# Final sums of the samples read, scaled and stored by SP on 128 partitions; empty groups without semaphore signals

**Trace summary.** One profiled execution on the slowest core, in us unless ns is written; L12 is line 12 of the kernel. 1 busy time (PEld: TensorE's weight loads), 2 busy tenths in 40 slices (PEclk: granted clock), 3 DMA queues, 4 the chain that ended last, 5 costly groups with the idle time before them and its releaser, 6 DMA issues. The chain is left out here.

```text
span 2514.2 us, 27705 instructions
## 1 busy us (share of the span) xinstructions
PE 2240.9 (89%) x7615; PEld 1121.0 (45%) x7616; DVE 852.5 (34%) x1969; ACT 550.3 (22%) x1061; POOL 286.1 (11%) x460
## 2 busy tenths in 40 slices
PE   4996999998895778999999849999999999999993
PEld 1343555444452444555554424444444444444441
DVE  4575642036541233445466431111111111111211
ACT  3410101235531322333322201111111111111111
POOL 0001011000001000000021121111111111111211
PEclk8998999999997777999999969999999999999997
DMA  9152131333547424222163245675658789687962
GB/s 378 71 214 48 57 86 48 140 101 99 169 144 242 158 108 174 67 78 85 61 233 131 81 163 156 216 275 170 211 190 326 260 329 343 206 307 278 323 200 59
DMA packets 106523, 438.90 MB, mean 175 GB/s; under 512 B 14955, under 2 KB 53579, under 8 KB 85883
## 3 DMA queue, kind: packets, MB, share of 16 engines
q1 hardware_dynamic: 76160, 309.46, 32.9%
q0 software_dynamic: 26160, 113.16, 16.5%
q10 hardware_dynamic: 4112, 15.14, 1.5%
HBM read 356.39 MB, written 83.10 MB: 175 GB/s over the span
## 5 line engine op out<-in xcount | busy, mean ns | idle before, releaser
L2410 PE MATMUL bank<-arena 128*128 128x512 f32 x1120 | 492.8, 596 | 14.6 <-issue 14.5
L2098 PE MATMUL bank<-arena 128*128 128x512 f32 (+1 forms) x960 | 358.3, 533 | 9.6 <-ACTq L1003 9.6
L2410 PEld LDWEIGHTS bank<-arena 128*128 128x128 f32 x1120 | 212.4, 190 | 291.0 <-issue 291.0
L2326 PE MATMUL bank<-arena 128*128 128x512 f32 (+1 forms) x544 | 267.8, 626 | 0.0
L2438 PE MATMUL bank<-arena 128*128 128x512 f32 x560 | 250.4, 600 | 9.0 <-issue 8.8
L2098 PEld LDWEIGHTS bank<-arena 128*128 128x128 f32 x960 | 168.5, 191 | 193.5 <-issue 192.8
L1990 DVE COPY arena<-bank 128x512 f32<-128x512 f32 x50 | 34.6, 693 | 549.1 <-PE bank L2425 549.1
L2438 PEld LDWEIGHTS bank<-arena 128*128 128x128 f32 x560 | 103.6, 190 | 133.0 <-issue 129.9
L2326 PEld LDWEIGHTS bank<-arena 128*128 128x128 f32 (+1 forms) x544 | 97.5, 195 | 88.4 <-issue 87.9
L2249 PE MATMUL bank<-arena 128*128 128x64 f32 x568 | 95.6, 302 | 31.1 <-DVEq L1733 17.3
L2198 PE MATMUL bank<-arena 128*128 128x512 f32 (+1 forms) x272 | 121.6, 600 | 0.0
(11 more groups left out here) (453 smaller groups left out, 2502.5 us busy)
## 6 DMA issues: line engine op xcount, KB each, us to landing
arena<-wg SPq DMA_DIRECT2D x32, 2048.0 KB
arena<-wu SPq DMA_DIRECT2D x32, 2048.0 KB, 15.1
arena<-wd SPq DMA_DIRECT2D x32, 2048.0 KB, 8.4
arena<-mod_w SPq DMA_DIRECT2D x12, 2048.0 KB, 18.1
z_d<-arena ACTq DMA_DIRECT2D x12, 1056.0 KB, 6.6
arena<-z_d POOLq DMA_DIRECT2D x10, 1056.0 KB, 8.3
arena<-kc POOLq DMA_DIRECT2D x8, 1280.0 KB, 7.6
arena<-vc POOLq DMA_DIRECT2D x8, 1280.0 KB, 8.1
```

The lines of the kernel that those rows point to most:

```text
L2098: ins = mm(bank[n % 2][:, 0:w], wz[:, i % 3, k, :], hT[:, k, t0:t0 + w], start=(k == 0), stop=(k == KT - 1))
L2326: ins = mm(bank[5 + q][0:r], l, wo[:, k, 512 * q:512 * q + 512], start=(k == 0), stop=(k == KT - 1))
L2410: ins = mm(bank[bk][:, :], xgT[:, s, k, :], m[w][:, k, :], start=(k == 0), stop=(k == KT - 1))
```

**Starting point.**

| | before |
|---|---|
| median of 3 runs | 2518.93 us (2513.8 to 2521.7) |
| profiled execution: its time, its span | 2515.9 us, 2514.2 us |
| busy share: PE, DVE, ACT, POOL | 89%, 34%, 22%, 11% |
| granted TensorE clock, mean | 0.933 of full speed |
| DVE product of 128x512 (line 2000), mean | 691 ns |
| POOL's indirect adds (line 916) | 50, mean 1586 ns |
| DVE idle before its first pass over the sums | 21.97 us |

**Computes.**

```python
def _moe(h, p):
    ...
    def expert_block(args):
        ids, e = args
        xb = h_pad[ids]
        return (jax.nn.silu(xb @ wg[e]) * (xb @ wu[e])) @ wd[e]

    out = lax.map(expert_block, (slot_tok.reshape(n_blk, MOE_BLK), blk_e))
    y = jnp.zeros((T + 1, D), f32).at[slot_tok].add(out.reshape(-1, D).astype(f32) * slot_w[:, None])
    return y[:T].reshape(Bn, L, D)
...
    x = x + (g2 * _moe(h2, p)).astype(dt)
```

**Patch.** SP takes over the last load and store from POOL. It waits for the last addition directly behind its own weight loads. The 64 rows of 1024 are cut in halves of 512, which lie on partitions 0 to 63 and 64 to 127, so each transfer becomes two and VectorE's two passes go over 128x512 in place of 64x1024. The gate rows and residual rows are laid out in the same way ahead of the experts. The `Else` with its semaphore signals is gone from the groups of TensorE, VectorE and ScalarE.

```diff
--- before.py
+++ after.py
@@ -217,6 +217,8 @@
         v1 = take(4096).rearrange("p (b c) -> p b c", b=16)
         v2 = take(4096).rearrange("p (b c) -> p b c", b=16)
         grow_s = take(3072, m_at).rearrange("p (n d) -> p n d", n=3)
+        fin = take(1536, m_at).rearrange("p (n d) -> p n d", n=3)
+        halves = [(h, slice(64 * h, 64 * h + 64), slice(512 * h, 512 * h + 512)) for h in range(2)]
         mixl = take(2 * 768).rearrange("p (n k t) -> p n k t", n=2, k=6)
         ma = take(2 * 528).rearrange("p (n q h c) -> p n q h c", n=2, q=2, h=4)
         od = take(2 * 256).rearrange("p (n c) -> p n c", n=2)
@@ -456,21 +458,15 @@
                 eng.wait_ge(S(name), before)
                 eng.sem_inc(S(name), n)
 
-        def groups(eng, body, signals=None):
+        def groups(eng, body):
 
 
             body(0)
             with eng.Fori(1, LAST) as it:
                 with eng.If(entry(eng, used, it * 2) > 0):
                     body(it)
-                if signals is not None:
-                    with eng.Else():
-                        skipped(eng, signals(it))
             with eng.If(entry(eng, used, LAST * 2) > 0):
                 body(LAST)
-            if signals is not None:
-                with eng.Else():
-                    skipped(eng, signals(LAST))
 
 
         block = ctx.enter_context(nc.Block())
@@ -685,8 +681,10 @@
                 sp.dma_start(g2p, mod_d[0:1, 5 * D:6 * D].broadcast_to([P, D])).then_inc(S("ld_g2"), 16)
                 sp.wait_ge(S("b7_free"), B7["l", NT - 1] + 1)
                 weights_of(1, None)
-                sp.dma_start(grow_s[0:64, 0], O["y"][TP:T]).then_inc(S("ld_fin"), 16)
-                sample_rows(grow_s[0:64, 1], 5, "ld_fin")
+                for h, rr, c in halves:
+                    sp.dma_start(fin[rr, 0], O["y"][TP:T, c]).then_inc(S("ld_fin"), 16)
+                    g2 = mod_d[1:9, 5 * D + 512 * h:5 * D + 512 * h + 512]
+                    sp.dma_start(fin[rr, 1], g2.unsqueeze(1).broadcast_to([NB, NS, 512])).then_inc(S("ld_fin"), 16)
 
             def moe(step):
                 sp.wait_ge(S("route_done"), 1)
@@ -695,6 +693,13 @@
                 for name in ("wg", "wu", "wd"):
                     for s in range(2):
                         sp.wait_ge(S(f"ld_{name}{s}"), 16 * NE // 2)
+                sp.wait_ge(S("acc"), entry(sp, nadd, 0, 32, 16 * NPAIR))
+                for h, rr, c in halves:
+                    sp.dma_start(fin[rr, 2], O["y"][T + P:T + P + 64, c]).then_inc(S("ld_sums"), 16)
+                sp.wait_ge(S("y_fin"), 1)
+                for h, rr, c in halves:
+                    sp.dma_start(O["y"][TP:T, c], fin[rr, 2]).then_inc(S("st_fin"), 16)
+                sp.wait_ge(S("st_fin"), 32)
 
             run({"mod": mod, "modp": modp, "z": z, "wq": wq, "qkv": qkv, "qkt": qkt, "tabl": tabl, "tabs": tab, "ldq": ldq, "bar": bar,
                  "ao": att_out, "so": smp_out, "ma": row_att, "mx": row_in, "xt": row_x, "st": row_out, "grow": grows,
@@ -937,16 +942,10 @@
                 for n in range(2):
                     gather(n + 2, n)
                 groups(pool, body)
-                landed, read = entry(pool, nadd, 0, 32, 16 * NPAIR), entry(pool, ngat, 0, 32, 16 * (LAST + 2))
+                read = entry(pool, ngat, 0, 32, 16 * (LAST + 2))
                 for s in range(2):
                     pool.wait_ge(S(f"ld_xg{s}"), read)
                     pool.sem_inc(S("xg_turn"), 1)
-                pool.wait_ge(S("acc"), landed)
-                pool.sem_inc(S("xg_turn"), 1)
-                pool.dma_start(grow_s[0:64, 2], O["y"][T + P:T + P + 64]).then_inc(S("ld_sums"), 16)
-                pool.wait_ge(S("y_fin"), 1)
-                pool.dma_start(O["y"][TP:T], grow_s[0:64, 2]).then_inc(S("st_fin"), 16)
-                pool.wait_ge(S("st_fin"), 16)
 
             run({"gluo": gluo, "Ac": conv, "Aw": decay, "As": scan, "B": sconv, "outA": outA, "s5prep": s5prep, "s5c": s5_out, "gluy": gluy, "outAn": out, "outBn": out, "outCn": out,
                  "bar": bar, "smp": smp, "rinit": rinit, "sc": scatter, "moe": moe})
@@ -1301,7 +1300,7 @@
                 silu(0)
                 xt_half(1, 1)
                 act.wait_ge(S("ld_g2"), 16)
-                groups(act, body, lambda it: [("silu", it * 2 + 1, 2), ("xtA", it * 2 + 2, 2), ("yA", it * 2, 2)])
+                groups(act, body)
 
             run({"mod": mod, "s5par": s5par, "norm1": norm1, "z": z, "A": lru, "Aw": decay, "s5c": s5_out, "gluy": gluy,
                  "glu": glu, "sqA": out_sq, "sqB": out_sq, "sqC": out_sq, "outA": out, "outB": out, "outC": out, "qkv": qkv, "qkn": qkn,
@@ -2018,11 +2017,11 @@
                 xt_half(0, 0)
                 hidden(0)
                 xt_half(1, 1)
-                groups(dve, body, lambda it: [("hT_ready", it * 2, 2), ("xtV", it * 2 + 2, 2), ("h_ready2", it * 2 + 1, 2), ("yV", it * 2, 2), ("yH", it * 2, 2)])
-                dve.wait_ge(S("ld_fin"), 16 * 2)
-                dve.wait_ge(S("ld_sums"), 16)
-                link(TT(grow_s[0:64, 2], grow_s[0:64, 2], grow_s[0:64, 1], ALU.mult))
-                link(TT(grow_s[0:64, 2], grow_s[0:64, 2], grow_s[0:64, 0], ALU.add))
+                groups(dve, body)
+                dve.wait_ge(S("ld_fin"), 16 * 4)
+                dve.wait_ge(S("ld_sums"), 32)
+                link(TT(fin[:, 2], fin[:, 2], fin[:, 1], ALU.mult))
+                link(TT(fin[:, 2], fin[:, 2], fin[:, 0], ALU.add))
                 dve.sem_inc(S("y_fin"), 1)
 
             run({"modp": modp, "s5par": s5par, "norm1": norm1, "Ac": conv, "Ap": lru, "As": scan, "B": sconv, "s5tab": s5tab,
@@ -2455,8 +2454,7 @@
                 turn(0, 0, 16)
                 choose(up, 0, 0, ("g_mm", "u_mm"))
                 turn(1, 1, 16)
-                groups(pe, body, lambda it: [("g_mm", it * 2 + 2, 2), ("u_mm", it * 2 + 2, 2), ("hT_mm", it * 2, 2), ("xT_mm", it * 4 + 4, 4),
-                                             ("y_mm", it * 2 + 1, 2)])
+                groups(pe, body)
 
             run({"modp": modp, "norm1": norm1, "z": z, "A": lru, "s5prep": s5prep, "s5a": s5_in, "s5b": s5_turn, "s5c": s5_out,
                  "glu": glu, "outA": out, "outB": out, "outC": out, "qkv": qkv, "qkt": qkt, "bar": barrier(pe),
```

**Predicted.** TensorE was taken to set the pace through the experts, with the change acting behind it. The tail's terms summed to a store landing at 2499.6 against 2508.2 us, 8.6 us earlier; forecast 2509.5 us, range 2503 to 2516.

**Effect.** The edit hardly moved the run time (-0.42%).

| | before | after |
|---|---|---|
| median | 2517.64 us (2509.43 to 2522.69, 21 runs) | 2506.18 us (2499.3 to 2511.45, 21 runs) |
| ratio | 1 | 0.9958, 95% interval 0.9949 to 0.9967 |
| span of the profiled execution | 2514.2 us | 2503.7 us |
| issue of the last scatter-add | 2485.38 us | 2486.59 us |
| from there to the end of the span | 28.8 us | 17.1 us |

A forecast was written before the change was run, and what follows sets the result against it.

The forecast's parts named there:

- SP's earlier start and shorter steps: Kernel's end: the 6.4 us between landing and load go, less 0.6 us; passes shrink from 1.22 to about 0.69 us.
- When the store has landed: Last store, after the experts: lands at 2499.6 us with SP issuing it, against 2508.2 before, 8.6 us earlier.
- That POOL does not bind again: Kernel's end: POOL is through its groups before 2497.93 us, so it does not set the end again.
- the 6.0 us behind the store stay: From the last store's landing to the end of the span: 6.0 us, left as they are.
- That the signals are off the path: Empty groups' signals: dropping them does not touch the end's path, as VectorE idles 22 us before its first pass.
- The way to a slower time: SP's transfers as long as its slowest small ones, branches costing TensorE 0.1 us per 25 used groups: 2521 us; slower 0.04.

**Why the prediction held, and which of its steps did not.**

**The main cause, and how much of it was named.** The end of the kernel had been one chain on POOL: it walked through the empty groups, then loaded the samples' sums, waited for VectorE, stored, and drained, a closing instruction of 5.6 us. The change takes load and store off it, so POOL starts its drain 11.4 us after the issue of the last scatter-add in place of 23.0, and in both kernels the end comes 5.7 to 5.8 us behind that start. With SP doing the last load and store and nothing else changed, partitions and signals as before, the kernel ran at 0.9962 of the time before (0.9947 to 0.9977), against 0.9958 (0.9949 to 0.9967) for the whole change; the stretch from the last scatter-add's issue to the end went from 28.8 to 17.4 us, and to 17.1 us with everything. Removing the signals alone gave 0.9994 (0.9981 to 1.0008). The two smaller parts add nothing that the times show. The prediction named the move of this tail to SP as the source of the gain. It put the gain down to SP's earlier start and shorter steps, and POOL's drain had no place in it.

**The time.** 2509.5 us was forecast with a gain of 8.6 us, the median is 2506.18, within 2503 to 2516, and the gain is 10.6 us by the ratio and 11.7 us by that stretch. (8.6 us below the 2518.93 us on record would be 2510.3; the forecast gives no working for the difference. Over 21 runs the median before is 2517.64.) The terms, forecast and measured:

| stretch, behind the last add's issue | forecast, before to after | measured, before to after |
|---|---|---|
| to the issue of the load | 12.6 to 6.7 us (0.6 of it for wake-up and issues) | 12.6 to 5.7 us |
| issue of the load to the first pass | 4.6 to 3.2 us | 4.6 to 3.6 us |
| first pass to issue of the store | 2.8 to 1.7 us | 2.8 to 1.5 us |
| store's issue until its engine drains | 2.9 to 2.6 us | 3.1 to 3.1 us |
| from there to the end | 6.0 to 6.0 us | 5.8 to 3.2 us |

**When the store has landed: right in mechanism, near in size.** The engine that stores is through 9.1 us earlier (23.0 to 13.9 us), against 8.6 forecast. The last add landed 5.7 us after its issue, not 6.2, and SP's load was out 20 ns later. VectorE's passes went from 1.22 to 0.69 us as estimated. The store was put at 2.0 us, with no working for the 0.3 above the 1.7 us of the stores that it was taken from; it measured 2.3.

**That POOL does not bind again, and that the 6.0 us behind the store stay: wrong on both counts.** Those 6 us were no fixed cost of ending. 5.6 of them are the drain at the close of POOL's program. After the change POOL drains while SP loads and stores, and it ends last: POOL at 2503.5, SP at 2500.5, end 2503.7. So the stretch behind the store fell by 2.6 us, which is most of the 3.1 us between 8.6 and 11.7, and the gain stopped 3 us short of what SP's tail would allow. That the time still fell into the range owes something to luck: it was added up along a path that no longer set the end, and the range reached 6.5 us to either side, against an error of 3.3. With the stores back on POOL the stretch from the last add was 21.2 us, its drain again behind them; with the walk through empty groups cut out it was 14.0 us, and SP ended it. With SP's load held back until POOL's walk was over, 5.8 us later, the end moved by 2.6 us only. The early start is thus worth less than the 6.8 us by which the load came earlier: without it 9.1 of the 11.7 us remain, from the drain beside the tail and shorter steps.

**That the signals are off the path, since VectorE is idle for 22 us ahead of its first pass: wrong for the changed kernel.** Idle in the profile is time without an instruction in the engine; VectorE's sequencer was walking through the empty groups. In the kernel before, its semaphore events for them (count, lengths in ns, first and last start in us) are:

```profile
L457 DVEq EVENT_SEMAPHORE  x40: 21/21/21, 2482.4 to 2497.7; - x40
```

The last one stands 12.3 us after the last add, 0.2 us ahead of the issue of POOL's load. That was early enough before, so the step did no harm to the sum. Once the sums land at 9.2 us it is not: with the signals put back into the changed kernel VectorE's first pass began at 12.3 us in place of 9.3. POOL's drain, which ended at 16.9 us with the signals and without, covered these 3.0 us. The removal of the signals thus shortens SP's tail once SP has taken over, and the times show nothing of it as long as POOL ends last.

**The way to a slower time** (slow small transfers on SP, dearer branches in the groups with tokens) did not come: the loads landed in 2.9 us, the stores in 2.3 us, and the kernel with the signals alone removed stayed at 0.9994, with 1.0008 as its upper bound.

**What to carry to other kernels.**

At the end of a kernel list when each engine's program closes, with the length of its drain, and not only the last data transfer: here the last engine to close set the time. The chain of waits doesn't show it: it ends with an issue of POOL at 2505.32 us before and with a pass of VectorE at 2496.60 us after, 8.9 and 7.1 us ahead of the end, and shows no drain. An engine whose close is long, here POOL with some 5.5 us, should be given no work behind the loop if another engine can do it. When a step moves to another engine, compare the new chain with all that its old engine still has to do; here that remainder gave the bound. An engine's idle time ahead of its last work may be a sequencer walking through empty iterations, which holds up work that is made ready earlier.

**What the runs showed of the hardware.**

POOL's closing drain took 5.46 us in four kernels in which SP did the last store (in the changed one it began 5.7 us after POOL's last add had landed), 5.63 us in the three in which POOL stored, and 8.0 us in the kernel without the walk through empty groups, where it began 3.7 us before the last add had landed. The drains of SP, ScalarE and VectorE took 8 to 17 ns in the kernel before and in the changed one, TensorE's 8 and 70 ns. They were not that short in every run: SP's took 374 ns where it began right behind the issue of the two loads (stores given back to POOL), ScalarE's 996 ns in the kernel without the walk. The Trainium skill, "VectorE: DVE Perf Modes", section "The DRAIN you can't avoid", has short drains of about 12 ns around a kernel on all five engines; by that, SP, ScalarE and VectorE roughly agree with it in these two traces, with 8 to 17 ns, and POOL does not, with 5626 and 5462 ns. The measurement decides. What POOL does in that time no run here shows.

In the kernel before, POOL's load was on the timeline for 0.62 us, and its data released VectorE 4.6 us after its start. The Trainium skill, "Perfetto Trace Analysis", section "DMA Instruction — SWDGE (GPSIMD)", says that the profile ends such an instruction when its descriptors (the list of pieces to be moved) are made, not when the data has moved. These two numbers fit that, as the data came 3.8 us after the record ended; they don't show what POOL did in the 0.62 us.

POOL took about 1.2 us for an empty group, with no work in it (1.8 and 1.4 us for two of them). Two successive readings of the table in the chain of waits of the kernel before (start us, length us) stand 1.20 us apart:

```profile
2490.78 0.29 POOLq L450
...
2491.98 0.29 POOLq L450
```
